# Unequal shares of the schedule for the delta-rule units, and two gate tiles one segment later

### What does this kernel compute?

```python
h = rms_norm(x, attn_norm)
proj = h @ w_in                      # q|k|v, z, a, b, x, y, two merge gates
qkv, z, a, b, xb, yb, gate_gdn, gate_lru = jnp.split(proj, offsets, axis=-1)
o_gdn = gated_deltanet_branch(qkv, z, a, b, ...)   # conv, chunked delta rule: 8 heads, 512 positions
o_lru = rglru_branch(xb, yb, ...)                  # conv, block gates, scan
merged = (jax.nn.sigmoid(gate_gdn) * (o_gdn @ w_branch_gdn)
          + jax.nn.sigmoid(gate_lru) * (o_lru @ w_branch_lru))
x = x + merged @ w_out
h = rms_norm(x, mlp_norm)
x = x + jnp.square(jax.nn.relu(h @ w_up)) @ w_down
return rms_norm(x, final_norm)
```

### What was edited?

The two gate tiles g0 and g1 move one segment later: g0 from beside x4 and x5 to beside x6 and x7, and the first half of g1 from there to the segment with no wide tile. The number of pieces is the same. The eight units, which had an eighth of the nominal time each, get it in the ratio of `UNIT_SHARES`: the first up to 1.3, the last two 0.6 and 0.5. No arithmetic is changed.

```diff
@@ SEGMENTS
     ("x2 x3", "g6 g7-"),
-    ("x4 x5", "-g7 g0"),
-    ("x6 x7", "g1-"),
-    ("", "-g1 g2 g3 l0 l1 l2 l3"),
+    ("x4 x5", "-g7"),
+    ("x6 x7", "g0"),
+    ("", "g1 g2 g3 l0 l1 l2 l3"),
 ]
@@
 UNITS = 2 * (T // P)
+UNIT_SHARES = (1.3, 1.2, 1.2, 1.2, 1.1, 0.9, 0.6, 0.5)
@@ build_schedule
     first_at, last_at = cum[tick_of[spans[0][1]]] + 16.0, cum[merge - 4] - UNITS_END
-    starts = [next(at for at in range(len(cum)) if cum[at] >= first_at + u * (last_at - first_at) / UNITS)
+    starts = [next(at for at in range(len(cum))
+                   if cum[at] >= first_at + sum(UNIT_SHARES[:u]) * (last_at - first_at) / sum(UNIT_SHARES))
               for u in range(UNITS + 1)] + [merge - 4]
```

### Where does the old version spend its time?

How to read it: one execution, slowest core, us unless ns; L and a number is a source line. 1 busy time by engine, 2 the same in 40 slices (tenths; PEclk the granted TensorE clock), 3 DMA queues, 4 the chain that set the end, 5 groups by cost and what they waited for, 6 DMA issues and landing times.

```text
span 1040.4 us, 13988 instructions; the slowest of 8 cores (1034.6 to 1040.4 us)
## 1 busy us (share of the span) xinstructions
PE 882.2 (85%) x5802; PEld 480.7 (46%) x5802; DVE 390.2 (38%) x687; ACT 255.1 (25%) x380; POOL 17.3 (2%) x48
## 2 busy tenths in 40 slices
PE   6998999999999999999999998676666666666676
PEld 5677877766565576766764434121221211111122
DVE  5778575665565767666655201000000000000001
ACT  5655233332131244433433201111111100000000
POOL 2000000000000000000000000000000000000000
PEclk9999999999999999999999999999999999999999
DMA  9763377558786767858899999999999999999995
GB/s 262 225 180 108 96 192 177 182 147 242 175 235 165 202 163 216 227 162 224 272 330 342 323 300 343 340 345 333 344 346 327 341 346 340 336 345 344 332 345 212
DMA packets 69647, 272.15 MB, mean 262 GB/s; under 512 B 8624, under 2 KB 27056, under 8 KB 47824
## 3 DMA queue, kind: packets, MB, share of 16 engines
q1 hardware_dynamic: 68240, 266.99, 81.9%
q0 software_dynamic: 1344, 4.26, 1.0%
HBM read 266.45 MB, written 4.78 MB: 261 GB/s over the span
## 4 chain that ended last, share of the span: by engine, by line
PE 47%; DMA 42%; DVE 7%; issue 1%; ACT 1%; SPq 0%; DVEq 0%; ACTq 0%
PE ps L827 21%; DMA w_more<-w_stream_in 19%; DMA w_raw<-w_stream_in 16%; PE ps L856 12%; PE ps L863 5%; DMA w_late<-w_stream_in 5%; PE ps L868 4%; DMA w_early<-w_stream_in 3%; DVE y_t L1334 1%; DVE w_lo L1325 1%; PE ps L1008 1%; PE ps L1025 1%; PE ps L1021 1%; DVE act L1682 1%; DVE rstd L1695 1%
## 5 line engine op out<-in xcount | busy, mean ns | idle before, releaser
L827 PE MATMUL ps<-act,w_hi 128*128 128x512 f32 x768 | 259.1, 419 | 12.3 <-DVE act L1682 8.6
L827 PEld LDWEIGHTS ps<-act,w_hi 128*128 128x128 f32 x768 | 140.7, 193 | 56.1 <-issue 20.0
L1661 DVE TENSOR_TENSOR x<-x,ps 128x256 f32<-128x256 f32 x8 | 3.4, 421 | 413.3 <-PE ps L863 413.3
L827 PE MATMUL ps<-act,w_lo 128*128 128x512 f32 x384 | 154.2, 402 | 0.0
L856 PE MATMUL ps<-w_raw,own_f 128*64 128x512 f32 x416 | 99.9, 600 | 0.0
L856 PE MATMUL ps<-w_more,u_f 128*64 128x512 f32 x256 | 62.6, 605 | 34.0 <-DMA w_more<-w_stream_in 34.0
L827 PEld LDWEIGHTS ps<-act,w_lo 128*128 128x128 f32 x384 | 73.6, 192 | 17.6
L856 PE MATMUL ps<-w_more,gate 128*64 128x512 f32 x224 | 55.4, 605 | 24.6 <-DMA w_more<-w_stream_in 24.6
L856 PE MATMUL ps<-w_raw,gate 128*64 128x512 f32 x192 | 47.7, 605 | 23.6 <-DMA w_raw<-w_stream_in 23.6
L1240 ACT ACTIVATE own_sum<-ps 128x512 f32<-128x512 f32 x16 | 9.5, 597 | 228.1 <-PE ps L856 228.1
L1325 DVE TENSOR_TENSOR w_lo<-w_raw,w_hi 128x1024 fp32r<-128x1024 f32 x41 | 50.1, 1222 | 37.7 <-ACT w_hi L1074 37.2
(11 more groups left out here) (277 smaller groups left out, 1017.1 us busy)
## 6 DMA issues: line engine op xcount, KB each, us to landing
w_more<-w_stream_in SPq DMA_DIRECT2D x80, 1024.0 KB, 9.2
w_raw<-w_stream_in SPq DMA_DIRECT2D x125, 512.0 KB, 7.3
w_raw<-w_stream_in SPq DMA_DIRECT2D x57, 1024.0 KB, 9.1
w_late<-w_stream_in SPq DMA_DIRECT2D x20, 1024.0 KB, 9.3
w_early<-w_stream_in SPq DMA_DIRECT2D x20, 512.0 KB, 6.9
w_early<-w_stream_in SPq DMA_DIRECT2D x10, 1024.0 KB, 9.4
kv_scratch<-s_t POOLq DMA_DIRECT2D x16, 256.0 KB, 5.3
x_raw<-x_t_in SPq DMA_DIRECT2D x3, 1024.0 KB, 15.9
```

Of the source, the lines that this page charges most:

```text
L827: mm = nc.tensor.matmul(ps[:, bank, :], wt[:, SPLIT_INDEX[n] % SPLIT, w], a[:, k, :], start=first and kk == 0 and i == 0, stop=last and kk ...
```

### How long did it take before?

| | us |
|---|---|
| median of 3 runs | 1048.5 (1047.16 to 1048.75) |
| span of the profiled execution (slowest core) | 1040.4 |
| spans of the 8 cores | 1034.6 to 1040.4 |
| TensorE matmul busy | 882.2 (85%) |
| VectorE busy | 390.2 (38%) |
| ScalarE busy | 255.1 (25%) |
| DMA | 272.15 MB, mean 262 GB/s |

### What did the forecast say?

TensorE bounds the kernel until the last wide tiles, then loads do. 21.0 us sooner less 12.2 and 3.1 gives 5.7 us less, 5 taken: 1043.5 us, 8 times in 10 between 1037 and 1052; faster 0.67, slower 0.19.

### What happened to the run time?

Slower: a run takes 0.93% more time than it did.

The changed kernel took 1058.96 us (median of 4 runs, from 1057.32) against 1048.62 us before: a ratio of 1.0093, 95% interval 1.0074 to 1.0112, about 9.8 us slower. I had forecast 1043.5 us.

A forecast was written before the change was run, and what follows sets the result against it.

The forecast's parts named there:

- 16.8 us of gain less 3.1: New shares: 1.2 units at 14.0 us of TensorE each leave the time before the opening; one more unit's inputs cost 3.1.
- the end is the opening plus the bytes left at about 340 GB/s: After x6 and x7 open the late slots, loads alone set the end, with TensorE's later work hidden.
- the opening comes 21.0 us sooner: Before the first use of x6 and x7: 16.8 us of unit work and 4.2 us of g0 leave.
- two rows of 0.239 us: Price of a g0 piece on TensorE: two matmuls of 0.239 us; 8 pieces and a fold make 4.2 us.
- eight pieces fewer cost 12.2 us and give back 4.2, so 8.0 net: 4.19 MB no longer loaded before the opening cost 12.2 us at 343 GB/s; g0's departure saves 4.2 us of TensorE.
- one more unit's inputs cost 3.1 us by their bytes: After the opening, four more inputs (1.05 MB) pass through the saturated queues, costing 3.1 us.
- the stall of TensorE is hidden: Unit 7's inputs come perhaps 15 us late, but pieces need 1.5 us of stream, 0.48 of TensorE, so it catches up.
- The strongest way to the other side: Unit 7 stops the stream 10 us or more, or the opening comes only 12 us sooner; end near 1052 us.

### Why was the prediction wrong?

The change cost 9.8 us (ratio 1.0093, interval 1.0074 to 1.0112; 1058.96 us), where 1043.5 us had been forecast.

Some words first. The weights come as a stream of pieces of 512 KB, each into a slot of the memory. A wide piece is multiplied for all 512 positions, an own piece for the core's 64. The opening is the moment when the last wide tiles, x6 and x7, come into use and more slots become free, so that the loads can run up to 34 pieces ahead instead of 14. A unit is one of the eight parts of the delta rule; its inputs are keys, values and decays, four transfers of 256 KB. The prediction's sum was 21.0 us for an earlier opening, less 12.2 us for eight pieces that are no longer loaded ahead of it, less 3.1 us for one more unit's inputs behind it.

**The main cause.** The moved tiles cost more than was reckoned, and the new shares, which were to pay for them, brought nothing. Moving the gate tiles alone, with equal shares, cost 10.5 us (ratio 1.0100, interval 1.0073 to 1.0126), the whole loss: 4.2 MB fewer were loaded by 500 us, about when the late slots open. The new shares were reckoned at 16.8 us of gain less 3.1; on top of the moved tiles they gave 0.7 us, which is within the noise, and without the moved tiles they cost 15.2 us (one run). The new shares did bring the opening forward and put 3.2 MB back by 500 us (94.0 against 90.8 MB with the tiles moved alone), but between 500 and 600 us the stream moved 3.2 MB less (29.7 against 32.9). There TensorE stood twice for the keys and values of units 6 and 7, 15.5 us on the slowest core, because SyncE asks for them in one queue with the loads; the slots filled, and loads waited 45.2 us for TensorE to finish own pieces instead of 5.2 (core 0, 480 to 700 us, after the opening). With the inputs of the last three units asked for by GpSimd the changed kernel lost only 5.8 us (ratio 1.0055), and the DMA share from 500 to 600 us was 1.00 instead of 0.93. So the one queue explains some 4 of the 9.8 us. The same edit on the kernel before changed nothing clear of the noise (1.0009).

**That the end is the opening plus the bytes left at about 340 GB/s: right only from 600 us on.** At 600 us the changed kernel is 3.5 MB behind, 10.3 us at 340 GB/s, and that is the loss. Between the opening and 600 us the rate did not hold: the changed kernel moved 296 GB/s from 500 to 600 us, the kernel before 322 (core 0).

**That the opening comes 21.0 us sooner: nearly right, with two errors against each other.** It came 17.9 us sooner on core 0 (485.1 against 503.0 us). The unit work was priced well where the tiles had moved: there the new shares brought the opening from 499.9 to 485.1, 14.8 us for the 16.8 of the sum. With the tiles as before, and the inputs asked for by GpSimd, they brought only 9.9 us (493.1). The own piece was priced at half: I took two rows of 0.239 us, but the profile records each of these matmuls twice. The trace of the kernel before shows it: the 128 pieces with the input u_f have 256 + 160 + 64 + 32 = 512 rows, four each, so a piece costs TensorE 0.96 us and not 0.48. By that the tile should have brought 8.0 us sooner and not 4.2; it brought 3.1, since SyncE came to the new loads late: ahead of them in its queue stand the next weights of the block gates, which wait for TensorE's gate matmul of x5 (15.4 us with the tiles moved alone, 12.0 in the changed kernel).

**That eight pieces fewer cost 12.2 us and give back 4.2, so 8.0 net: the first right, the net too small.** Tiles moved alone: 4.2 MB fewer by 500 us, as reckoned, and 10.5 us in all. That 8.0 lies near it is partly luck: with the right price of an own piece the same sum gives 12.2 - 8.0 = 4.2 net. The own pieces had stood just ahead of wide ones and had given slots back at once; without them SyncE issued no load for 17 us (56 GB/s from 485 to 500 us).

**That one more unit's inputs cost 3.1 us by their bytes: too low, by an estimate about half of what they cost.** Eight sets of keys and values added to the kernel before, in the stretch set by loads, cost 1.8 us each once idle time is taken off (2.7 with it), against 1.54 by bytes. The decays cost more than that. From 500 to 600 us the DMA engines of core 0 were busy for 2.2 to 3.3 us more than the bytes need at 340 GB/s with the old shares (share 0.98 at 322 GB/s, 0.99 at 329), and for 5.6 to 6.5 us more in each of the four kernels with the new shares (0.93 at 296 in two, 0.88 at 280, 1.00 at 318). So the inputs that moved into this stretch took about 3 us beyond their bytes, by this estimate mostly for the decays, since a set of keys and values took 0.3 us beyond its own. No run has the decays by themselves.

**That the stall of TensorE is hidden: wrong, and this is the step that failed.** I had seen that unit 7's inputs would be asked for behind a queue of loads, about 15 us late, and took it for harmless, since a piece needs 1.5 us of the stream and, as I thought, 0.48 of TensorE, so that the slots would never fill. They did fill. Measured, TensorE stood 15.5 us on the slowest core, loads waited 45.2 us for its own pieces, and the DMA share from 500 to 600 us fell from 0.98 to 0.93 (core 0). Four things were missed. The piece costs TensorE 0.96 us, so it catches up half as fast as reckoned, and units and folds come on top. Unit 6 is late as well, and its stop (7.3 us) falls among the wide pieces of x6 and x7, whose end opens the other late slots, so at that moment there are not 34 slots to fill. A stop also lowers TensorE's granted clock: eight matmuls took 2.07 us instead of 1.05 after each, at a granted clock of 0.51 and 0.54 of full speed. The Trainium skill, "TensorE: Matmul & The Clock Gate", section "Part 1: The HAM clock gate (the "warmup" mystery)", has this clock at either 1.2 or 2.4 GHz; by that, the time of a matmul doubles, and the trace agrees (2.07 against 1.05). And the stops are followed by the units' own work, which TensorE owes before it takes the next pieces. What each of the four is worth was not measured. The strongest way to the other side that I named, slots that do fill, with 1052 us, is what happened, at nearly twice the distance from the forecast (15.5 us against 8.5), the dearer tiles included.

**What one queue did beside that.** SyncE waits for a unit's results before it asks for the next unit's inputs, and the loads behind that wait as well. With the new shares alone the time was longer than with the full change: 1060.8 us (one run), with a wait of 17.6 us of TensorE for a unit's values and of 20.0 us of SyncE for unit results. With the inputs in GpSimd's queue the same kernel took 1.0023 of the time before. The Trainium skill, "DMA: Bandwidth & Descriptors", section "Queues, rings and completion order", says that each DMA engine takes turns between the queue rows that have work. One might expect from it that a small transfer lands sooner in a row of its own; here it did not: a unit's values landed 10.1 and 10.6 us after GpSimd asked for them, and 9.3 and 10.2 us after SyncE did (core 0). The Trainium skill, "DMA: Bandwidth & Descriptors", section "Anatomy of one DMA — SWDGE (gpsimd) path", says that waits on semaphores are held by the issuing sequencer and not by the DMA engines. By that, a second issuer should ask sooner, since it does not stand in the waits of the loads; the trace agrees: GpSimd asked at 499.2 and 543.6 us, SyncE at 502.5 and 552.8, and TensorE waited 3.8 us instead of 11.7 (core 0).

**What stays open.** Even with the inputs asked for by GpSimd the new shares alone are 2.4 us slower than the kernel before, not some 10 faster. The opening came 9.9 us sooner and 1.9 MB more were loaded by 500 us (5.6 us of loads), but 2.6 MB less (7.6 us) from 500 to 600. Of these 7.6 us some 5 are DMA engines that stood still and some 2.6 the dear transfers, by the shares above. The slots fill there too (loads waited 41.4 us for TensorE's own pieces), with a wait for a unit's values of only 3.4 to 5.3 us. So the stop for the inputs is not the only reason why they fill. Whether it is the amount of TensorE's work in the last segment or the chain of the short units was not separated.

### What carries over to other kernels?

Work of the engine that is the limit now may be moved past the point where the loads take over, but the bytes that such work brings along, and those of tiles moved with it, must not leave the stretch in which the loads have room: here 4.2 MB moved out of it cost 10.5 us. Small inputs that a dependent chain needs soon do not belong in one in-order queue with a stream that runs far ahead, since each then waits for what the other waits for. "The engine catches up later" is worth only as many slots as are open at the moment of the stop, so count those at that moment and not at the end of the stage. And where the DMA engines are the limit, price a transfer by the time that they are busy with it and not by its bytes alone.

### What did the runs show of the hardware that I had not expected?

- The profile has two rows for one float32 matmul of the own tiles (512 rows for the 128 pieces with the input u_f, of two matmuls each: 256 + 160 + 64 + 32), so a price per row must be multiplied by the rows counted per piece, and not by the matmuls in the code.
- A transfer of 256 KB that was asked for while the loads filled the DMA engines (a unit's values) took 9.2 to 10.6 us to land on the eight cores of the changed kernel after 480 us; in the kernel before the median of three was 5.0 us and only the last, in the full stretch, took 10.3 (core 4).
- The same transfers asked for by another engine landed no faster (10.1 and 10.6 us against 9.3 and 10.2, core 0); they shortened the wait of TensorE from 11.7 to 3.8 us because they were asked for 3.3 and 9.2 us sooner.
- A DMA share of 1.00 does not mean full speed: just after the decays of a unit were asked for, the DMA engines moved 193 GB/s at a share of 1.00 (510 to 520 us, changed kernel with the inputs asked for by GpSimd, core 0), against 338 GB/s at 1.00 in the same window with only loads and one set of keys and values.
- After a stop of 7.3 or 8.2 us the granted clock was low: 0.51 of full speed from 510 to 520 us, 0.54 from 560 to 570 us. After one of 3.8 us (inputs asked for by GpSimd, core 0) eight matmuls took 2.07 us too.
